# Bias rows of heads 2 to 11 loaded through another engine's DMA queue, at another place in the order

**Profile.** The page is one execution under the profiler, slowest core; times in us unless marked ns, Lnnn a source line. Parts: engine busy times, 40 slices in busy tenths (PEclk is TensorE's granted clock), DMA queues, the critical chain, the costliest instruction groups (busy, mean ns, idle before and its releaser), DMA issues.

```text
span 448.0 us, 8014 instructions; the slowest of 8 cores (434.4 to 448.0 us)
## 1 busy us (share of the span) xinstructions
PE 405.6 (91%) x3177; PEld 384.8 (86%) x3177; DVE 188.0 (42%) x513; ACT 130.0 (29%) x255; POOL 145.7 (33%) x202
## 2 busy tenths in 40 slices
PE   1998889779999999889998948999999999999994
PEld 1897889669998998679798948889999999999994
DVE  1789513822969784940212503531333333320002
ACT  3943213111434443546415201631300000010000
POOL 5934272628264647726334300004200000001121
PEclk9999999897999999989999989999999999999998
DMA  7976999999979693385479987944887878877601
GB/s 151 339 224 142 240 273 224 225 193 223 177 284 237 178 210 117 116 339 180 153 243 304 303 302 220 346 187 147 270 288 285 287 279 292 283 285 281 241 1 50
DMA packets 21597, 102.13 MB, mean 228 GB/s; under 512 B 4668, under 2 KB 7448, under 8 KB 13132
## 3 DMA queue, kind: packets, MB, share of 16 engines
q1 hardware_dynamic: 18000, 85.71, 57.9%
q0 software_dynamic: 3392, 15.85, 16.3%
q10 hardware_dynamic: 168, 0.06, 0.1%
HBM read 91.90 MB, written 14.45 MB: 237 GB/s over the span
## 4 chain that ended last, share of the span: by engine, by line
PE 65%; DMA 19%; POOL 6%; DVE 4%; issue 3%; ACT 2%; DVEq 0%; ACTq 0%; SPq 0%; POOLq 0%
PE bank L696 26%; PE bank L680 22%; DMA raw<-w_dram 12%; PE bank L988 9%; DMA ks_T<-ks_dram 3%; DVE yc L1380 2%; DMA strip<-o_scratch_dram 2%; DMA o_scratch_dram<-o_tab 2%; PE bank L774 1%; PE bank L755 1%; DMA table<-table_dram 1%; POOL bias L592 1%; PE bank L859 1%; PE bank L763 1%; POOL g_tab L528 1%
## 5 line engine op out<-in xcount | busy, mean ns | idle before, releaser
L696 PE MATMUL bank<-xn,raw 128*128 128x136 f32 x832 | 98.6, 281 | 5.7 <-DMA raw<-w_dram 5.7
L696 PEld LDWEIGHTS bank<-xn,raw 128*128 128x128 f32 x832 | 98.1, 192 | 5.9 <-DMA raw<-w_dram 5.9
L680 PE MATMUL bank<-h,w_hi 128*128 128x356 f32 (+1 forms) x384 | 81.4, 330 | 4.7 <-POOL w_lo L377 2.5
L642 POOL TENSOR_SCALAR xn<-xT,vec 128x136 f32<-128x136 f32 x24 | 18.1, 755 | 193.6 <-DVEq L1492 193.5
L680 PEld LDWEIGHTS bank<-h,w_hi 128*128 128x128 f32 x384 | 65.8, 193 | 7.1 <-DVE w_lo L377 2.9
L377 POOL TENSOR_TENSOR w_lo<-raw,w_hi 128x1024 fp32r<-128x1024 f32 x18 | 43.2, 2400 | 70.1 <-ACT w_hi L1004 70.0
L680 PE MATMUL bank<-m_part,w_hi 128*128 128x256 f32 x256 | 48.3, 289 | 4.0 <-issue 1.7
L1004 ACT ACTIVATE w_hi<-raw 128x1024 fp32r<-128x1024 f32 x30 | 31.4, 1053 | 69.5 <-DMA raw<-w_dram 43.0
L680 PE MATMUL bank<-h,w_lo 128*128 128x356 f32 (+1 forms) x192 | 49.2, 324 | 0.0
L680 PEld LDWEIGHTS bank<-m_part,w_hi 128*128 128x128 f32 x256 | 40.1, 193 | 5.6 <-issue 2.5
L696 PE MATMUL bank<-mixT,raw 128*128 128x136 f32 x352 | 41.7, 279 | 0.9 <-issue 0.9
(11 more groups left out here) (200 smaller groups left out, 494.3 us busy)
## 6 DMA issues: line engine op xcount, KB each, us to landing
raw<-w_dram SPq DMA_DIRECT2D x63, 1024.0 KB, 6.1
ks_T<-ks_dram POOLq DMA_DIRECT2D x5, 768.0 KB, 15.5
out_ks_dram<-ks_T SPq DMA_DIRECT2D x5, 768.0 KB, 20.8
vs<-vs_dram POOLq DMA_DIRECT2D x1, 3840.0 KB, 16.8
out_vcs_dram<-vs SPq DMA_DIRECT2D x1, 3840.0 KB, 20.4
strip<-e_scratch_dram POOLq DMA_DIRECT2D x12, 256.0 KB, 8.4
x_all<-x_dram SPq DMA_DIRECT2D x8, 356.0 KB, 8.9
out_ck_dram<-ck_dram SPq DMA_DIRECT2D x3, 768.0 KB
```

The lines of the kernel that those rows point to most:

```text
L642: pool.tensor_scalar(xn2[:, k, :], xT[:, k, :], vec[:, gain + k:gain + k + 1], None, ALU.mult)\
L680: last = pe.matmul(out[:, 0:cn], wt[i][:, w], rhs[:, kc, part, c0:c0 + cn], start=kc == 0 and m == 0, stop=kc == KC - 1 and m == 2)
L696: last = pe.matmul(out[:, 0:OT], w[:, kc * P:(kc + 1) * P], rhs[:, kc, 0:OT], start=kc == 0, stop=kc == KC - 1)
```

**Timings so far.**

| what | value |
|---|---|
| median of 3 runs (lowest to highest) | 457.11 us (453.85 to 471.58) |
| the profiled execution: its time, its span | 449.8 us, 448.0 us |
| TensorE matmul busy | 405.6 us (91%) |
| VectorE, ScalarE, GpSimd busy | 188.0, 130.0, 145.7 us |
| chain that ended last: TensorE, DMA, GpSimd | 65%, 19%, 6% |
| TensorE busy from 102 to 180 us | 33.00 of 33, 22.72 of 23, 22.00 of 22 us |
| TensorE busy from 180 to 195 us | 11.15 of 15 us |

**Reference program.**

```python
bias = rel_bias(table, dilation * jnp.maximum(sub_dist, 0))       # one row of values per head
s = jnp.einsum('gnqhd,gnkhd->gnhqk', qb, kk) * ATT_SCALE + bias[None, None]
p, lse = masked_softmax_stats(s, valid[None, :, None])
o = jnp.einsum('gnhqk,gnkhd->gnqhd', p, vv)
```

**Patch.** For heads 2 to 11 the two transfers that fill a strip are issued by ScalarE, on its hardware queue, and not by GpSimd. Before, GpSimd issued those of head h+2 right after it had built the bias table of head h. Now ScalarE issues those of both heads of pair c in stage c, after the softmax of pair c-1 and after `next_high(("V", c))`, which makes the high part of the split slice two places after V(c): V(c+1), or the second memory slice in the last stage. That call waits until TensorE has multiplied V(c). Heads 0 and 1 stay on GpSimd's queue with a semaphore of their own. One wait on `xg_made` is added in GpSimd.

```diff
-            def load_strip(head):
+            pool.dma_start(kmask[:, :], A["kmask"].partition_broadcast(P)).then_inc(mask_in, 16)
+            for head in range(2):
                 i = head % 2
                 for name, length, a, n in (("e_scratch", E_LEN, 0, E_STRIP), ("o_scratch", O_LEN, E_STRIP, O_STRIP)):
                     pool.dma_start(strip[i][:, a:a + n], bass.AP(tensor=A[name].tensor, offset=head * length,
-                                                                 ap=[[1, P], [1, n]])).then_inc(strip_in[i], 16)
-
-            pool.dma_start(kmask[:, :], A["kmask"].partition_broadcast(P)).then_inc(mask_in, 16)
-            load_strip(0)
-            load_strip(1)
+                                                                 ap=[[1, P], [1, n]])).then_inc(strip_first[i], 16)
...
             def build_bias(c, hh):
                 head = 2 * c + hh
-                pool.wait_ge(strip_in[hh], 32 * (c + 1))
+                pool.wait_ge(*((strip_in[hh], 32 * c) if c else (strip_first[hh], 32)))
...
                 pool.tensor_copy(out[:, OWN:OT], kmask[:, OWN:OT]).then_inc(bias_made, 1)
-                if c < PAIRS - 1:
-                    pool.wait_ge(bias_made, head + 1)
-                    load_strip(head + 2)
...
             pool.wait_ge(squared, KC)
+            pool.wait_ge(xg_made, 1)
             load_keys(1)
...
+            def load_strip(head):
+                i = head % 2
+                for name, length, a, n in (("e_scratch", E_LEN, 0, E_STRIP), ("o_scratch", O_LEN, E_STRIP, O_STRIP)):
+                    act.dma_start(strip[i][:, a:a + n], bass.AP(tensor=A[name].tensor, offset=head * length,
+                                                                ap=[[1, P], [1, n]])).then_inc(strip_in[i], 16)
+
             for c in range(1, PAIRS):
                 read_turned_v(c - 1)
                 next_high(("K", c))
...
                 softmax(c - 1, 0)
                 softmax(c - 1, 1)
                 next_high(("V", c))
+
+                act.wait_ge(bias_made, 2 * c)
+                load_strip(2 * c)
+                load_strip(2 * c + 1)
                 if c == 2:
                     memory_squares()
```

More of the change, by code:

```diff
@@ L312, in layer_step @@
         dstrip_in, vs_in, mem_in, cm_in = map(sem, ("dstrip_in", "vs_in", "mem_in", "cm_in"))
+        strip_first = sems("strip_first", 2)
         ks_in, ks_out, vs_out = sems("ks_in", 2), sems("ks_out", 2), sem("vs_out")
```

**Forecast.** The prediction took the attention stages as one loop over TensorE, ScalarE and GpSimd, with TensorE hardly idle. Some 5 us for pairs 2 to 4 and 12.8 us for the last pair, about 17 us, gave 474 us, range 463 to 486.

**Outcome.** The kernel now needs 5.2% more time.

The kernel with the change is slower: 1.0519 times the time before, 95% interval 1.0369 to 1.0669, which is about 479 us against a median of 455.48 us of the runs beside it. Its executions took 474.95 to 497.24 us.

What follows compares the result with a forecast made beforehand.

Steps and rivals of the forecast that it cites:

- The chain: After each value slice: high part 1.06 us, landing, two bias tables about 5 us, low part 2.41 us, then next value slice.
- The last pair: End of the last stage: memory's low part follows late bias tables; 26.5 us to the next memory slices, 12.8 us more.
- The middle stages: Pairs 2 to 4: late bias rows make each lose about 1 to 2 us, some 5 us together.
- an estimated landing of 7 us: Bias rows on a hardware queue of their own, against 6.3 to 15.5 us by GpSimd's queue.
- 14.9 us of room: TensorE's time for the chain in a middle stage, from 134.41 to 149.26 us.
- A term too many: ScalarE's high part of the next slice, 1.06 us, counted ahead of the landing.
- The sum: Whole kernel: middle pairs some 5 us and last pair 12.8 us more, given as about 17 us.
- The way to no slowdown: Rows land in 4 us, no middle pair waits, later weight waits absorb the last pair's delay: 458 us; within 2% chance 0.17.

**Why the prediction was right in direction, and where it was too low.**

The main cause of the slowdown is the moment at which the strips are issued, not the queue that carries them. With the strips on ScalarE's hardware queue but issued at the head of the stage, the kernel took 1.0024 times the time before (0.9953 to 1.0095). With them issued behind the high part that waits for the value slice, it took 1.0519 times (1.0369 to 1.0669). With GpSimd's queue kept and only the moment made as late, the last value slice came 13.3 us later than before, against 11.3 us with the change.

**The chain.** The prediction said that the load, hung on the end of a value slice, puts landing, two bias tables and GpSimd's next low part into the path of TensorE's next value slice. The traces of the slowest cores show that: GpSimd waited 85.1 us for strips instead of 7.7 us, and TensorE stood idle before its value slices of stages 3 to 5 for 5.71, 2.77 and 1.92 us, each time until GpSimd's low part was made.

**The last pair.** Its part was sized at 12.8 us, because the low part of the memory, on which TensorE's first memory slice waits, stands behind the late bias tables in GpSimd's order. Measured are 11.8 us (25.3 us from the last value slice to the second memory slice, 13.5 us before). With the memory's low part made ahead of the tables the distance was 13.3 us, and with the last pair alone late it was 25.2 us. The mechanism was right; that the size came so close is partly luck, since errors in its terms cancelled: the tables began 4.2 us after the issue, not 7 us, while the first memory slice took 5.49 us, not 3.6 us.

**The middle stages: the step that failed.** The late loads of pairs 2 to 4, which hold up the value slices of stages 3 to 5, were sized at 5 us, from an estimated landing of 7 us. Even by those terms it was 16.0 us of chain against 14.9 us of room, 1.1 us for each of three pairs, and not 5 us. Measured are 11.3 us (last value slice at 188.2 us against 176.9 us, medians of eight cores), of which 1.4 us lie ahead of stage 3. A second kernel, in which only the memory's low part is moved ahead of the last bias tables, is the same up to that point and lost 7.6 us. What the runs show in place of the 7 us: from the first issue of a pair to its first bias table it took 11.9, 9.3 and 8.5 us in stages 2 to 4 with the change, and 11.1, 7.9 and 6.3 us in that second kernel. With the times of the change, and without the high part (below), the prediction's own chain gives about 9 us, an estimate. The prediction took a hardware queue to be quicker than GpSimd's. It is not, here: with GpSimd issuing at the same late moment the times were 13.1, 9.3 and 7.8 us. The Trainium skill's page "DMA: Bandwidth & Descriptors", section "Issuing engines are not separate DMA queues", says that transfers from every engine run on the same 16 DMA engines and interleave; these times of the two queues agree.

**A term that was missing.** TensorE came back slower from the two longer waits. On the slowest core the value slice of stage 3 took 10.75 us after its 5.71 us of idling, with a granted clock of 0.80 of full speed in the stretch from 122 to 139 us, where the same slice before took 8.01 us: 2.7 us on top of the wait itself. The slice of stage 4 took 9.5 us after 2.77 us, the one of stage 5 8.0 us after 1.92 us. Only waits, and no slower slices, were in the sum.

**A term too many.** ScalarE's instruction for the high part, 1.06 us long, was put in front of the landing. ScalarE's queue issued the first transfer 0.02 us after that instruction had started (190.47 against 190.45 us), not after its end.

**The sum.** 17 us were forecast (the two parts, 5 and 12.8 us, add up to 17.8 us), 22.9 us were lost by the second memory slice (213.2 against 190.3 us) and 22.1 us by the end (median spans 465.9 and 443.8 us). The way to no slowdown that the prediction named, a landing in 4 us in the middle stages and later waits for weights that take the rest up, did not happen: the middle landings are given above, and from the second memory slice to the end the cores took 253.1 us, and 254.4 us before. The forecast of 474 us is 3.7% above the 457.11 us that it started from; the measured ratio is 5.2% above.

**What to carry to other kernels.**

A transfer whose landing is hidden by an early issue loses that cover when its issue is put behind another engine's wait: look up what the instruction just ahead of the new place waits for, and count the landing from there. Then follow the receiving engine's order past the data: here more than half of the loss (11.8 of 22.9 us) came from work behind the late tables, in GpSimd's order, that did not need them. And take landing times from rows of the same stretch, not from the kind of queue.

**What the runs showed of the hardware that was not expected.**

The same four transfers (704 KB) take very different times, on either queue: the first table began 11.9 us after the issue in stage 2 and 4.2 us after it in stage 5 on ScalarE's queue, 13.1 and 5.9 us on GpSimd's. The stretches of core 0 with the change, with busy times of the engines, granted clock, DMA share and GB/s:

```profile
108.00:122.00 14.00, 14.00 (x111) 12.22 (x110) 11.33 (x33) 7.04 (x14) 1.66 (x4) 1.00 0.84 187
122.00:139.00 17.00, 11.29 (x57) 10.84 (x60) 7.67 (x15) 2.42 (x5) 7.95 (x10) 0.80 0.54 163
...
191.00:206.00 15.00, 1.91 (x19) 1.37 (x13) 6.10 (x28) 2.35 (x7) 10.69 (x13) 0.63 0.30 49
```

The slow landing goes with a DMA share (mean busy share of the DMA engines) of 0.84, the quick one with 0.30. No run changes that load alone, so it is not shown that the load is the cause. The last column but two shows the granted clock of TensorE: 1.00 while TensorE was busy throughout, a mean of 0.80 where it had idled 5.71 us, and 0.63 where it was busy for 1.91 of 15 us. The levels are 1.2 and 2.4 GHz, so such a mean is a mixture of both. The memory slice behind that idling took 5.49 us; those that follow one after another took 2.85 to 3.09 us. The Trainium skill's page "TensorE: Matmul & The Clock Gate", section "What's actually happening", says that the clock is gated by how busy the engine has been; these rows agree.
